# VectorE's order in the expert retrieval of a two-layer trunk, and half of the third part's tiles left unsplit

**Profiler page.** One profiled execution on the slowest core, in us unless ns is written; L12 is line 12 of the kernel. 1 busy time (PEld: TensorE's weight loads), 2 busy tenths in 40 slices (PEclk: granted clock), 3 DMA queues, 4 the chain that ended last, 5 costly groups with the idle time before them and its releaser, 6 DMA issues.

```text
span 2875.1 us, 55108 instructions
## 1 busy us (share of the span) xinstructions
PE 2562.9 (89%) x21740; PEld 2016.4 (70%) x21740; DVE 2201.5 (77%) x4401; ACT 877.7 (31%) x1447; POOL 1121.0 (39%) x699
## 2 busy tenths in 40 slices
PE   7978988899977999998779898899959999997788
PEld 5936767599965777776557554799847777774565
DVE  1625262579986999998779794589968999997778
ACT  3322232235401333332223322444203333332233
POOL 3500000158932554553226100569624554552244
PEclk8967989899998999999989999999989999998999
DMA  6333311235575999998669314345658998996677
GB/s 254 125 133 110 120 61 61 70 125 172 183 246 194 360 359 327 364 351 295 212 195 377 134 66 157 107 140 177 229 178 313 360 362 326 356 359 213 207 272 278
DMA packets 177596, 641.96 MB, mean 223 GB/s; under 512 B 20512, under 2 KB 22560, under 8 KB 177184
## 3 DMA queue, kind: packets, MB, share of 16 engines
q1 hardware_dynamic: 103712, 371.41, 36.4%
q0 software_dynamic: 73728, 268.47, 25.9%
HBM read 637.96 MB, written 1.84 MB: 223 GB/s over the span
## 4 chain that ended last, share of the span: by engine, by line
PE 55%; DVE 32%; issue 4%; DMA 3%; ACT 3%; POOL 1%; SPq 1%; ACTq 0%; DVEq 0%
PE banks L1435 17%; PE banks L1505 11%; DVE rows L2044 8%; DVE split L2025 6%; PE banks L1118 5%; DVE picks L2051 4%; PE banks L1376 4%; PE banks L1514 4%; DVE hot_i L1996 4%; PE banks L1190 3%; DVE hot_g L2006 3%; DVE gated L2018 2%; DMA ring<-in_w_tiles 2%; DVE hot_j L2000 2%; ACT split L786 2%
## 5 line engine op out<-in xcount | busy, mean ns | idle before, releaser
L1435 PE MATMUL banks<-h_parts,split 128*128 128x256 f32 (+1 forms) x6144 | 824.8, 293 | 11.6 <-POOL h_parts L731 10.3
L1435 PEld LDWEIGHTS banks<-h_parts,split 128*128 128x128 f32 x6144 | 787.2, 192 | 15.8 <-issue 9.3
L714 POOL TENSOR_TENSOR split<-ring,split 128x1024 fp32r<-128x1024 f32 x128 | 342.6, 2696 | 704.9 <-ACT split L786 704.4
L786 ACT ACTIVATE split<-ring 128x1024 fp32r<-128x1024 f32 x416 | 437.2, 1052 | 437.5 <-PE banks L1435 339.3
L724 POOL DMA_INDIRECT rows<-in_e_v,row_at x256 | 352.7, 1378 | 482.8 <-DVE picks L2051 444.8
L1505 PE MATMUL banks<-split,coef_parts 128*128 128x512 f32 x1920 | 503.6, 416 | 22.2 <-DVE coef_parts L2035 22.2
L724 POOL DMA_INDIRECT rows<-in_u_rows,row_at x256 | 340.3, 1329 | 443.9 <-DVE dots L2044 411.9
L2025 DVE TENSOR_TENSOR split<-ring,split 128x1024 fp32r<-128x1024 f32 x288 | 354.0, 1229 | 169.8 <-ACT split L786 169.3
L1505 PEld LDWEIGHTS banks<-split,coef_parts 128*128 128x128 f32 x1920 | 375.9, 201 | 109.7 <-DVE coef_parts L2035 25.7
L1514 PE MATMUL banks<-ring,coef_whole 128*128 128x512 f32 x768 | 349.5, 598 | 0.1
L2051 DVE SCALAR_TENSOR_TENSOR picks<-rows,row_gate,picks 128x1024 f32<-128x1024 f32 x252 | 315.7, 1277 | 1.6 <-DMA rows<-in_e_v,row_at 1.6
(11 more groups left out here) (281 smaller groups left out, 2762.3 us busy)
## 6 DMA issues: line engine op xcount, KB each, us to landing
ring<-in_e_u SPq DMA_DIRECT2D x256, 512.0 KB, 5.2
ring<-in_e_v SPq DMA_DIRECT2D x256, 512.0 KB, 5.3
ring<-in_w_tiles SPq DMA_DIRECT2D x167, 512.0 KB, 3.8
arena<-in_w_tiles SPq DMA_DIRECT2D x9, 512.0 KB, 16.3
rows<-in_u_rows,row_at POOLq DMA_INDIRECT x256, 6.5
rows<-in_e_v,row_at POOLq DMA_INDIRECT x256, 6.5
smallm<-in_w_tiles SPq DMA_DIRECT2D x4, 512.0 KB, 9.1
x_sb<-in_x_t SPq DMA_DIRECT2D x2, 768.0 KB, 6.8
```

The lines of the kernel that those rows point to most:

```text
L714: pool.tensor_tensor(split[:, (2 * p_ + 1) * D:(2 * p_ + 2) * D], ring[:, r * D:(r + 1) * D], split[:, 2 * p_ * D:(2 * p_ + 1) * D].bitcas ...
L786: act.activation(split[:, 2 * p_ * D:(2 * p_ + 1) * D], ring[:, r * D:(r + 1) * D], ACT.Copy)\
L1435: mm = pe.matmul(out, part(e, x, c * P, (c + 1) * P), hp4[:, y, c, t0:], start=(c == 0 and x == 0 and y == 0), stop=(c == DC - 1 and x == 1))
```

**Old kernel.**

| what | value |
|---|---|
| time, median of 3 runs | 2879.59 us (2870.89 to 2879.84) |
| profiled execution: time / span | 2876.98 us / 2875.1 us |
| TensorE matmul busy | 2562.9 us (89%) |
| VectorE busy | 2201.5 us (77%) |
| ScalarE busy | 877.7 us (31%) |
| GpSimd busy | 1121.0 us (39%) |
| TensorE's granted clock, mean | 0.939 of full |
| chain that ended last | PE 55%, DVE 32%, issue 4%, DMA 3%, ACT 3% |

**Computes.**

```python
def block(xb):                       # D = 1024, N_KEYS = 128, 8 heads, top 16
    q = (xb @ wq).reshape(P, PEER_HEADS, 2, D_HALF)
    s = jnp.einsum('phcd,ckd->phck', q, sk)
    sv, si = lax.top_k(s, PEER_TOPK)
    cand = (sv[:, :, 0, :, None] + sv[:, :, 1, None, :]).reshape(P, PEER_HEADS, 256)
    cidx = (si[:, :, 0, :, None] * N_KEYS + si[:, :, 1, None, :]).reshape(P, PEER_HEADS, 256)
    fv, fi = lax.top_k(cand, PEER_TOPK)
    eidx = jnp.take_along_axis(cidx, fi, axis=-1)
    gate = jax.nn.softmax(fv, axis=-1)
    ue, ve = eu[eidx], ev[eidx]
    act = jax.nn.gelu(jnp.einsum('phkd,pd->phk', ue, xb), approximate=False)
    return jnp.einsum('phk,phkd->pd', gate * act, ve)
x = x + gt2 * _peer(h, l, p)         # at the end of both layers
```

**Change tried.** In VectorE's step the rows come right behind the one-hots and gates, then a part's last gate, then the coefficients' rest, and the tile's rest comes last. The rest of a split tile whose place in the ring was held by an unsplit one is made in the step two tiles ahead of its use, not four (`RESTS_AT`). In the phase from tile 208 the kinds are DNDN, not DDND. On ScalarE the Gelu of a u tile comes ahead of the coefficients and the rounding of that step.

```diff
-    Phase(208, 8, "vvvv", "DDND", (1, 1, 1, 1), None, 0, 2, 3, (1, 1, 1, 1)),
+    Phase(208, 8, "vvvv", "DNDN", (1, 1, 1, 1), None, 0, 2, 3, (1, 1, 1, 1)),
...
+RESTS_AT, _at = {e: [] for e in range(N_START, SEQ_TILES)}, 0
+for _e in range(N_START + SPLIT, SEQ_TILES):
+    if KIND[_e] == "D":
+        _at = max(_at, _e - 2 if KIND[_e - RING] == "N" else _e - SPLIT)
+        RESTS_AT[_at].append(_e)
...
                             act.wait_ge(tile_used, val(i, 4, E0 + e + 1 + SPLIT))
+                            if stage.what[k] == "u":
+                                act.activation(buf4[:, stage.uq % 2, bass.ds(val(i, stage.n_u, stage.u0 + n), 1), :]
+                                               .rearrange("p o t -> p (o t)"), bank[(6, 5)[n % 2]][:, 0:TL], ACT.Gelu)\
+                                   .then_inc(gelu_done, 1)
+                                n += 1
                             if k in own and not last:
                                 coef_hi(i + 1, k)
...
                                 round_tile(l, e + SPLIT, it=i)
-                            if stage.what[k] == "u":
-                                act.activation(buf4[:, stage.uq % 2, bass.ds(val(i, stage.n_u, stage.u0 + n), 1), :]
-                                               .rearrange("p o t -> p (o t)"), bank[(6, 5)[n % 2]][:, 0:TL], ACT.Gelu)\
-                                   .then_inc(gelu_done, 1)
-                                n += 1
...
-                            if e + SPLIT < SEQ_TILES and KIND[e + SPLIT] == "D":
-                                rest(e + SPLIT)
-                            if k in split_v(stage) and i + 1 < stage.bodies:
-                                coef_lo(at, i + 1, k)
-                            if i == stage.bodies - 1 and k == 3 and stage.gq is not None:
-                                gate(g - 1)
                             for _ in range(stage.rows[k]):
                                 take_row(row)
                                 row += 1
+                            if i == stage.bodies - 1 and k == 3 and stage.gq is not None:
+                                gate(g - 1)
+                            if k in split_v(stage) and i + 1 < stage.bodies:
+                                coef_lo(at, i + 1, k)
+                            for x in RESTS_AT[e]:
+                                rest(x)
```

**Predicted.** The prediction took a loop through TensorE, ScalarE and VectorE to bound the third part, with the first two long parts full. It took 45 us there plus about 3 us for unblocked rests: 2879.6 - 48 = 2832 us, range 2806 to 2858.

**Effect.** The edit saved 2.8% of the run time.

The changed kernel takes 2795.40 us (median of 4 runs, 2792.03 to 2799.02), beside 2879.17 us for the kernel before: ratio 0.9716, 95% interval 0.9692 to 0.9739, so 84 us or 2.8% less. The forecast was 2832 us, 2806 to 2858; the direction was right and the size too small.

The account below looks back on a forecast made before the run.

Parts of the forecast that it names:

- a loop through value products, rounding, rest, row, one-hots and gate: Third part, 1340 to 1500 us: no engine is full, and a loop through three engines bounds it at 10.25 us a lap.
- 1.6 us off each lap: Third part: row (1.20 us) and coefficient rest (0.42 us) leave the lap, about 1.6 us of it.
- 52 us for 32 laps: Third part of both layers: sixteen laps each, 32 x 1.6 = 52 us at best, of which 45 us was kept.
- the lap of 10.25 us: Third part before the change: two laps between value products in 20.50 us, 10.25 us a lap, each two tiles.
- held back for waits that would remain: Third part: 45 us kept of 52 us at best, since some waits remain.
- 3 us for rests that no longer block VectorE behind unsplit tiles: Where split tiles follow unsplit ones: rests no longer block VectorE, about 3 us gained.
- half a rest less in VectorE's work per lap: Third part: unsplit tiles take half a rest (1.11 us) and half a coefficient rest from VectorE's 7.8 us, leaving 7.0 us.
- The full parts: First two long parts: TensorE, VectorE and DMA are nearly full, so a new order can't buy much there.
- The way to a slower kernel: Two full parts: late rests make TensorE wait 1.20 us a body, 77 us, about 2910 us; slower had chance 0.05.

**Why the forecast had the direction right and the size too small.**

**The main cause was named rightly.** The kernel got faster mainly because VectorE's row and coefficient rest left a loop of engines in the third part. The forecast said that in the third part (tiles 208 to 239) a loop through value products, rounding, rest, row, one-hots and gate bounds the kernel, and that taking the row out of it would shorten every lap. Putting VectorE's rows, last gate and coefficient rest ahead of the tile's rest in that part alone, with nothing else changed, made the kernel 60 us faster (2816.63 for 2876.37 us), and the third part fell from 165.5 to 136.6 us. That is the larger part of the 84 us. It is a loop and not a sum of work: with each rest there made twice, a lap at full clock grew from 8.08 to 9.36 us, by the whole 1.24 us of the added operation, while VectorE was busy 8.67 us of it. The Trainium skill says in "DVE: scalar operands, raw-bit mode, write accounting and state across instructions", section "Flops that outlive an instruction", that VectorE's queue is one in-order queue. The trace agrees: the row taken at 1409.99 us had landed at 1389.89 us, stood behind a rest that waited for ScalarE, and the lap paid its 1.20 us.

**The gain of the third part was sized too small: the clock was not in the sum.** The forecast took 1.6 us off each lap, the row (1.20 us) and the coefficient rest (0.42 us), called 52 us for 32 laps the best there is, and kept 45 us of it. The third part gave 66 us. The 1.6 us were right for a lap at full clock: 9.6 to 9.7 us before, 8.1 us after. But the lap of 10.25 us that the forecast started from is the mean of one of 9.69 us and one of 10.81 us, and the longer began with a group of value products of 4.06 us instead of 2.86 us, for which TensorE was granted a clock of 0.70; at its higher level of 2.4 GHz (1.00) the group takes 2.86 us. Before, six laps in each layer began so; after, none behind the part's first. Twelve times 1.20 us is an estimate of 14 us for both layers, which the forecast had in its rows and left standing as if fixed. The other 7 us of the 21 that are missing are those that it held back for waits that would remain. As the laps at the part's two ends are not like the others, this split of the 21 us is an estimate, too.

What brought the clock down was the wait. TensorE idled 2.3 to 3.0 us ahead of the products in each lap before, and 0.74 us after. With the rests made twice it idled 2.0 us again, the clock of every second lap or so fell (0.82 in one of 10.97 us), its products took 4.30 and 4.45 us, and the kernel took 2850.73 us, 55 us above the changed one. With the new order in the third part alone, and the kinds of before, its longest wait for a gate there was 1.4 us and the clock 1.00. The Trainium skill ("TensorE: Matmul & The Clock Gate", section "HAM oscillation — how this bites in real kernels") describes a loop whose wait sends TensorE back to the lower clock in turn after turn. The rows agree in kind; here the waits are for VectorE and not for a load, and only a part of the laps is slow.

**The entry into the first long part was taken for 3 us and gave 28.** The forecast looked at one stretch of full work and one of the third part, and allowed 3 us for rests that no longer block VectorE behind unsplit tiles. In the trace of before VectorE waited three times, 22.7 us in one layer, for tiles whose loads could only start when an unsplit tile had left its place. With the rests two tiles ahead and the new order 11.5 us behind loads are left. From the opening to the end of long part 1 the change gave 28 us over both layers; 20 us of them (10 us a layer) go when the rests are put four ahead again, and that kernel took 2827.23 us, 32 us more (another 8 us of it in long part 2).

**The unsplit tiles were credited, and they cost.** The forecast counted on half a rest less in VectorE's work per lap, down to 7.0 us; it measured 7.4 us, and it doesn't set the lap. With the kinds of before put back into the changed kernel it took 2783.48 us, 12 us less than with the change's kinds; and the new kinds alone in the kernel before made it 1.1% slower (2913.59 us), with two laps of 20.53 us for 20.50. They shorten the third part by 3 to 5 us a layer once the order is new, where with three split tiles of four VectorE's own work fills one of two laps, and lengthen the fourth by 10 to 12 us: two split tiles take over places from unsplit ones, and their loads of 5.35 and 7.23 us stand bare on the chain. The forecast had no term for the fourth part, which took 22 us back over both layers.

**The full parts stood, as forecast.** The way to a slower kernel was that rests, now last in a step, come late in the two long parts, at 1.20 us for each body of four tiles. It did not occur: with the new order alone the two parts took 219.7 and 214.6 us, for 218.1 and 218.0 us, and VectorE is 98.5% busy in a stretch of long part 1 for 99.0% before. In the changed kernel long part 1 took 227.6 us, but with a wait of 9.5 us for a late tile at its start; such waits stood in the opening before, which fell from 114.6 to 89.7 us.

Sum over both layers, by the two profiles, the forecast's term in brackets: third part -66 us (-45), opening and long part 1 -28 (-3), long part 2 -4 (0), fourth part +22 (0), ahead of it all -2 (0); together -78 us of span (-48), beside -84 us between the medians. So two terms were far too small and one was missing, and the last took back a good part of what the others gave; that the total was not further off is luck.

**What to carry to other kernels.**

Where engines feed each other in a loop and none is full, put work that needs nothing of this turn ahead of the operation that waits for another engine, not behind it; the lap loses its whole duration, as long as no engine's own work fills it. When a wait in a loop is shortened, look at TensorE's clock in that stretch as well: a clock below 1.00 there is a term of the sum. And look at the entries of stages by the waits of each engine, apart from the steady stretches: an operation placed early "for lead" behind a load that can't yet start blocks all that is queued behind it.

**What the runs showed of the hardware that was not expected.**

TensorE's clock fell in a loop whose single waits were short: 2.0 us of idle time ahead of the products in laps of 9.36 us, and the next lap ran at 0.82 of full clock (10.97 us). With 0.74 us of idle time in laps of 8.1 us the clock was 1.00 throughout the stretch, and so it was with single waits of up to 1.4 us (new order in the third part alone). What lies between 1.4 and 2.0 us was not tried.
